# Seven-product form on two unequal parts of the tokens, for every feature tile of both feed-forward layers

**Profiler page.** One profiled execution on the slowest core, in us unless ns is written; L12 is line 12 of the kernel. 1 busy time (PEld: TensorE's weight loads), 2 busy tenths in 40 slices (PEclk: granted clock), 3 DMA queues, 4 the chain that ended last, 5 costly groups with the idle time before them and its releaser, 6 DMA issues.

```text
span 1260.5 us, 18989 instructions; the slowest of 8 cores (1254.4 to 1260.5 us)
## 1 busy us (share of the span) xinstructions
PE 1159.1 (92%) x6429; PEld 590.6 (47%) x6525; DVE 643.2 (51%) x1146; ACT 428.7 (34%) x717; POOL 280.4 (22%) x445
## 2 busy tenths in 40 slices
PE   1699999999998989889979998988999999999997
PEld 1344566654443445435434444544444445664443
DVE  0345677743326879567243366555543347772232
ACT  2353354522314446523101254352223315541111
POOL 2200334311122134320210132322112023330000
PEclk9999999999999999999989999998999999999999
DMA  9994986643369461617999479676994383332322
GB/s 175 211 183 65 158 128 119 114 98 108 107 140 198 123 127 34 118 27 109 156 166 162 70 231 187 107 139 110 165 164 130 84 150 56 56 65 91 109 100 100
DMA packets 44014, 155.70 MB, mean 124 GB/s; under 512 B 5624, under 2 KB 5904, under 8 KB 43920
## 3 DMA queue, kind: packets, MB, share of 16 engines
q0 software_dynamic: 27312, 97.66, 48.3%
q1 hardware_dynamic: 14880, 50.53, 13.0%
q10 hardware_dynamic: 1728, 6.29, 1.3%
HBM read 226.93 MB, written 25.19 MB: 200 GB/s over the span
## 4 chain that ended last, share of the span: by engine, by line
PE 81%; DMA 6%; DVE 4%; ACT 3%; issue 3%; POOL 1%; ACTq 0%; DVEq 0%; SPq 0%; POOLq 0%
PE ps L580 80%; DMA sb_W<-w_all 5%; DMA sb_U<-x_in 2%; PE ps L666 1%; DVE sb_bn L1382 1%; ACT sb_xn L1025 1%; ACT sb_U L1008 0%; DVE sb_Sb L1315 0%; PE ps L792 0%; DVE sb_bn L1352 0%; DVE sb_U L1396 0%; POOL sb_W L1463 0%; ACT sb_xn L1047 0%; ACT sb_U L1047 0%; POOL sb_ssq L1474 0%
## 5 line engine op out<-in xcount | busy, mean ns | idle before, releaser
L580 PE MATMUL ps<-sb_hT,sb_W 128*128 128x512 bf16 (+1 forms) x2046 | 441.7, 367 | 10.1 <-DMA sb_W<-w_all 4.4
L580 PEld LDWEIGHTS ps<-sb_hT,sb_W 128*128 128x128 bf16 x2088 | 203.7, 99 | 216.8 <-issue 16.9
L580 PE MATMUL ps<-sb_W,sb_U 128*128 128x512 bf16 x1222 | 271.1, 379 | 1.4
L580 PEld LDWEIGHTS ps<-sb_W,sb_U 128*128 128x128 bf16 x1248 | 121.6, 98 | 144.3
L1463 POOL DMA_DIRECT2D sb_W<-w_all x186 | 102.0, 557 | 382.9 <-PE ps L580 372.8
L580 PE MATMUL ps<-sb_W,sb_hT 128*128 128x512 bf16 x748 | 174.2, 387 | 12.8 <-DVE sb_U L1213 3.5
L580 PEld LDWEIGHTS ps<-sb_W,sb_hT 128*128 128x128 bf16 x768 | 75.1, 100 | 102.0 <-issue 21.5
L580 PE MATMUL ps<-sb_U,sb_W 128*128 128x512 bf16 (+1 forms) x476 | 109.3, 374 | 9.9 <-DVE sb_modc L1140 6.3
L945 ACT ACTIVATE sb_junk<-ps 128x1024 bf16<-128x1024 f32 x35 | 35.8, 1023 | 194.4 <-PE ps L580 194.4
L1199 DVE SCALAR_TENSOR_TENSOR sb_t<-ps,sb_ssq,sb_RG 128x1024 f32<-128x1024 f32 x24 | 30.8, 1284 | 122.8 <-POOL sb_ssq L1474 122.8
L1471 POOL TENSOR_SCALAR sb_ssq<-sb_ssq 128x1 f32<-128x1 f32 x72 | 18.4, 255 | 321.0 <-ACT sb_junk L945 207.9
(11 more groups left out here) (187 smaller groups left out, 1290.3 us busy)
## 6 DMA issues: line engine op xcount, KB each, us to landing
sb_W<-w_all POOLq DMA_DIRECT2D x186, 512.0 KB, 12.1
xs<-sb_xb SPq DMA_DIRECT2D x24, 512.0 KB, 3.9
sb_xb<-xs SPq DMA_DIRECT2D x24, 512.0 KB, 4.4
sb_U<-x_in SPq DMA_DIRECT2D x12, 512.0 KB, 17.0
sb_xb<-x_in SPq DMA_DIRECT2D x12, 512.0 KB, 5.8
y_out<-sb_xb SPq DMA_DIRECT2D x11, 512.0 KB, 2.9
st_out<-sb_Sb ACTq DMA_DIRECT2D x6, 512.0 KB, 9.3
st_out<-sb_Sa ACTq DMA_DIRECT2D x5, 512.0 KB, 10.0
```

The lines of the kernel that those rows point to most:

```text
L580: ins = pe.matmul(out, lhsT=lhsT, rhs=rhs, start=start, stop=stop, skip_group_check=again)
```

**Old kernel.**

| what | us |
|---|---|
| time, median of 2 runs | 1263.56 (1261.95 to 1265.16) |
| the profiled execution's own time | 1262.09 |
| span of its slowest core (core 0) | 1260.5 |
| spans of the other cores | 1254.4 to 1260.4 |
| TensorE busy | 1159.1 (92%) |
| VectorE busy | 643.2 (51%) |
| ScalarE busy | 428.7 (34%) |
| GpSimd busy | 280.4 (22%) |

**Computes.**

```python
def _swiglu(h, w1, w2):
    a, b = jnp.split(h @ w1, 2, axis=-1)
    return (jax.nn.silu(a) * b) @ w2

def _layer(x, mod, ...):
    hh = _rms(x, g_norm[0]) * (1 + mo(1)) + mo(0)
    x = x + 0.5 * mo(2) * _rms(_swiglu(hh, w_ffn1_in, w_ffn1_out), g_norm[1])
    hh = _rms(x, g_norm[2]) * (1 + mo(4)) + mo(3)
    y, Sf, Sb = _mixer(hh, ...)
    x = x + mo(5) * _rms(y, g_norm[3])
    hh = _rms(x, g_norm[4]) * (1 + mo(7)) + mo(6)
    x = x + 0.5 * mo(8) * _rms(_swiglu(hh, w_ffn2_in, w_ffn2_out), g_norm[5])
    return x, Sf, Sb
```

**Modification.** In each feed-forward layer the tokens are in two parts, each with halves of its own. Layer 0 keeps two parts of 768 tokens (halves of 384). Layer 2 has a part of 1024 (halves of 512) and one of 512 (halves of 256). In layer 0, tiles 0 to 7 are plain on part 0 only (two tiles of 384 tokens) and take the seven-product form on part 1. In layer 2, tiles 0 to 3 are plain on part 0 and take the form on part 1; tiles 4 to 10 take it on both parts, part 0 of all seven first, while the mixer's last blocks are finished. A run of steps in which the tile changes at each step has new weight sums at each step. Tiles past these are done as before, part 0 and then part 1.

```diff
-FIRST7 = {0: 8, 2: 11}
+HALVES = {0: ((0, 384), (768, 384)), 2: ((0, 512), (1024, 256))}
+GROUPS = {0: ((0, 3), (3, 6), (6, 8), (8, 12)), 1: ((0, 4), (4, 8), (8, 12)), 2: ((0, 4), (4, 8), (8, 12))}
+STEPS7 = {0: [(j, 1) for j in range(8)] + [(j, p) for j in range(8, NJ) for p in range(2)],
+          2: [(j, 0) for j in range(4, 11)] + [(j, 1) for j in range(4, 11)] + [(j, 1) for j in range(4)] + [(j, p) for j in range(11, NJ) for p in range(2)]}
...
+def visits7(L):
+
+    out = []
+    for n, (j, p) in enumerate(STEPS7[L]):
+        if out and out[-1][0] == j:
+            out[-1][2] = n
+        else:
+            out.append([j, n, n])
+    return out
```

```diff
-    for i, (j, t) in enumerate([(j, 0) for j in range(5)] + [(j, 1) for j in range(5)] + [(j, t) for j in range(5, 8) for t in range(2)]):
+    for i, (j, t) in enumerate([(0, 0), (1, 0), (0, 1), (1, 1)] + [(j, t) for j in range(2, 8) for t in range(2)]):
...
     for n in range(steps7(0)):
         on("seven", 0, n)
         j, p = group7(0, n)
-        if p and j in (9, 13):
-            on("ada", 3 if j == 9 else 4)
-        if p and j in (10, 14):
-            on("mt", 3 if j == 10 else 4)
+        if n in (3, 13, 21):
+            on("ada", {3: 2, 13: 3, 21: 4}[n])
+        if n in (15, 23):
+            on("mt", 3 if n == 15 else 4)
+        if 1 <= n < 5:
+            on("tsum", 0, 0, n - 1)
...
             on("sp", G, e, t)
+            if G == 0 and i in (4, 10):
+                on("ada", 5 if i == 4 else 6)
...
-            if G == 0 and e < 4:
-                on("ada", 5 + e)
-            if G == 0 and e in (2, 3):
-                on("mt", 4 + e)
+            if G == 0 and e == 2:
+                on("ada", 7)
+            if G == 0 and e in (0, 4):
+                on("mt", 6 if e == 0 else 7)
+            if G == 1 and e >= 4:
+                on("tsum", 2, 0, e - 4)
+        if G == 1:
+            on("ssum", 2, 0)
+            on("ssum", 2, 1)
...
-    for j in range(7):
-        if j < 4:
-            on("W", 1, 8 + j)
...
-        on("hid", 2, 4 + j, 0)
-        if j >= 3:
-            on("T", 2, 5 + j)
...
-        on("hid", 2, 4 + j, 1)
-    for i, j in enumerate([4 + i for i in range(7)] + [0, 1, 2, 3]):
-        on("hid", 2, j, 2)
...
+    for n in range(steps7(2)):
+        if n < 4:
+            on("W", 1, 8 + n)
+        on("seven", 2, n)
+        if n < 4:
+            on("post", 1, 8 + n)
+        if 2 <= n < 6:
+            on("sq", 2, 6 + n)
+            on("pre", 2, 6 + n)
+        if 3 <= n < 7:
+            on("T", 2, 5 + n)
+        if n == 6:
+            for q in range(4):
+                on("mod", 2, 2, q)
+            for k in range(4):
+                on("tsum", 2, 1, k)
+        if n == 24:
+            on("ada", 8)
```

```diff
+            def bank7(L, n, which):
+
+                if L == 2 and n < 7:
+                    return {"X": n % 2, "Y": 3, "Z": 2}[which]
+                return {"X": n % 3, "Y": 3 + n % 2, "Z": 5 + n % 2}[which]
...
-                mm(ps[:, bank, 0:384], left(k), right(k), start and k == 0, k == 3, *(names if k == 3 else []), again=not start)
+                mm(ps[:, bank, 0:w_], left(k), right(k), start and k == 0, k == 3, *(names if k == 3 else []), again=not start)
...
-                j, p = group7(L, n)
-                if p == 0 and FIRST7[L] < j < NJ - 1:
-                    ssum(L, j + 1)
+                vv = visit7(L, n)
+                if 0 < vv < len(visits7(L)) - 1 and visits7(L)[vv][1] == n:
+                    ssum(L, vv + 1)
```

In layer 2 the fourth weight sum goes to a buffer of its own, since the slot is used again for the second part. The gelu of `vs` in the mixer alternates among three buffers instead of two:

```diff
-        VS = [sgl, r_t]
+        def VS_(cidx):
+
+            return (sgl, RB[:], r_t)[cidx % 8 % 3]
...
-                free = ("vn", cidx - 2) if cidx - 2 >= first else ("rg", last - 1 + cidx % 2)
+                free = {0: ("rg", last - 1), 1: ("vn", 7) if G else ("y_read", 0, 11), 2: ("rg", last)}.get(cidx - first, ("vn", cidx - 3))
```

More of the change, by code:

```diff
@@ L162, in order @@
     on("setup")
-    for c in range(4):
+    for c in range(3):
         on("sq", 0, c)
@@ L177, in order @@
     on("mod", 0, 0, 3)
-    for c in range(4, 8):
+    for c in range(3, 6):
         on("sq", 0, c)
         on("pre", 0, c)
-    for i, (j, t) in enumerate([(j, 0) for j in range(5)] + [(j, 1) for j in range(5)] + [(j, t) for j in range(5, 8) for t in range(2)]):
+    for i, (j, t) in enumerate([(0, 0), (1, 0), (0, 1), (1, 1)] + [(j, t) for j in range(2, 8) for t in range(2)]):
+        if i == 0:
+            on("T", 0, 3)
+            on("T", 0, 4)
         on("hid", 0, j, t)
-        if i < 4:
-            on("T", 0, i + 4)
-        if i == 3:
+        if i == 0:
+            on("T", 0, 5)
             for q in range(4):
                 on("mod", 0, 1, q)
[L188 to L193, removed]
+        if 1 <= i < 7:
+            on("sq", 0, i + 5)
+            on("pre", 0, i + 5)
+        if 3 <= i < 9:
+            on("T", 0, i + 3)
+        if i == 5:
             for q in range(4):
                 on("mod", 0, 2, q)
+        if i == 9:
+            for q in range(4):
+                on("mod", 0, 3, q)
+            for k in range(4):
+                on("tsum", 0, 1, k)
+            on("ssum", 0, 0)
+        if i == 10:
             on("tab")
@@ L198, in order @@
             on("rs")
[L199 to L205, removed]
+            on("ssum", 0, 1)
     for n in range(steps7(0)):
@@ L582, in mm, with feat @@
                     ins.then_inc(*m.up("pe_sum", *names))
-            def feat(group, b, before, wname, c0, rhs, ready, last, *names):
+            def feat(group, b, before, wname, c0, rhs, ready, last, *names, width=512):
                 for k in range(8):
@@ L598, in toks @@
                     w = W(nm)
[L599 removed]
+                    for x in m.need("pe", *before, ("w", nm), ("hm", 1, group_of(1, cidx), 7)):
                         pe.wait_ge(*x)
@@ L645, in ada @@
             def ada(r):
-                b, before = banks.take(("ada_ps", r), ("adar", r)) if r < 3 or r > 4 else banks.give(7, 1, ("ada_ps", r), ("adar", r))
+                b, before = banks.take(("ada_ps", r), ("adar", r)) if r in (2, 5, 6, 7) else banks.give(7, 1, ("ada_ps", r), ("adar", r))
                 for k in range(8):
@@ L659, in T @@
                 group = ("T_ps", L, cidx)
-                b, before = banks.give(banks.at(("T_ps", 1, 5)), 1, group, ("hT", 1, 7)) if (L, cidx) == (1, 7) else banks.take(group, ("hT", L, cidx))
+                if (L, cidx) == (1, 7):
+                    b, before = banks.give(banks.at(("T_ps", 1, 5)), 1, group, ("hT", 1, 7))
+                elif L == 2 and cidx >= 8:
+                    b, before = banks.give(4 + cidx % 2, 1, group, ("hT", 2, cidx))
+                else:
+                    b, before = banks.take(group, ("hT", L, cidx))
                 out = ps[:, b, :].bitcast(BF16)
@@ L702, in seven @@
+                done = [slots.free(slot7(L, n))] if lasts7(L)[j] == n else []
+                product(L, n, bank7(L, n, "X"), (), half4(L, n, 1, 1), lambda k: right[:, k, :], [("c22", L, n), ("tsum", L, p, 2)], False, ("P4", L, n), *done)
             def seven(L, n):
                 j, p = group7(L, n)
[L704 to L712, removed]
@@ L713, in seven @@
-                product(bx, (), lambda k: S2[:, k, :], lambda k: T2[:, k, :], [("ssum", L, j, 1), ("tsum", L, p, 1), ("r1", L, n)], False, ("P6", L, n))
+                vv = visit7(L, n)
+                S1, S2, S4 = (ssum_(L, vv, i) for i in range(3))
+                S3 = ssum_(L, vv, 3) if L == 2 else None
+                T1, T2, T3 = tsum_(L, p, 0), tsum_(L, p, 1), tsum_(L, p, 3)
+                tokens = [("hm", L, g, 7) for g in range(len(GROUPS[L]))][(-2 if L == 0 else -1) if p else 0:None if p else -1]
@@ new lines, in seven @@
+                bx, before = banks.give(bank7(L, n, "X"), 1, ("X", L, n), ("hlo", L, n))
+                product(L, n, bx, before, half4(L, n, 0, 0), tok4(L, n, 0, 0), [("w", slot7(L, n)), *tokens], True, ("P1", L, n))
+                bz, before = banks.give(bank7(L, n, "Z"), 1, ("Z", L, n), ("c11", L, n))
+                product(L, n, bz, before, half4(L, n, 0, 1), tok4(L, n, 1, 0), [], True, ("P2", L, n))
+                by, before = banks.give(bank7(L, n, "Y"), 1, ("Y", L, n), ("c12", L, n))
@@ L980, in last7 @@
                 s12(L, steps7(L) - 1)
-                junk_by[0] = ("hhi", L, steps7(L) - 1)
+                if L == 0:
+                    junk_by[0] = ("hhi", L, steps7(L) - 1)
             def K(G, cidx):
@@ L1173, in mod @@
             def mod(L, g, q):
-                gs = slice(512 * g, 512 * g + 512)
-                s = 1 if g == 2 else 0
+                lo, hi = GROUPS[L][g]
+                gs = slice(128 * lo, 128 * hi)
+                s = 1 if lo >= 8 else 0
                 for k in (2 * q, 2 * q + 1):
                     o_ = 8 * (k % 2) + 2 * q + s
-                    for w in m.need("dve", ("hT", L, 4 * g + 3), ("modc", L, q)):
+                    for w in m.need("dve", ("hT", L, hi - 1), ("modc", L, q)):
```

(44 more changed lines are left out.)

198 lines of the change are left out of this document (108 added, 90 removed).

**Outcome.** The edit cost 1.8% of the run time.

The changed kernel took 1287.61 us (median of 9 runs) against 1263.17 us before (8 runs on the same chip). The ratio is 1.0183, with a 95% interval of 1.0164 to 1.0202, so it is slower by about 23 us.

The account below looks back on a forecast made before the run. The prediction took TensorE to bound the kernel nearly everywhere. Its terms, -5 +3 -6 +8 +6 +3 +1 -11 -1.5 -1, summed to -3.5 us; it took 1259 us, losses being partly hidden, with a range of 1240 to 1275.

Parts of the forecast that it names:

- The start and the first layer: Start and layer 0: seven-product form on half of eight tiles' tokens -5, token differences +3, smaller first token group -1 us.
- The post and norm work among the wide steps: Last layer, 1024-token steps: post and norm work among them was to cost +3 us.
- The eleven narrow steps: Last layer, eleven 512-token parts: 3.47 us plain, 3.0 on paper, some 4.2 with the chain of new weight sums; +8 us.
- What bounds the kernel: Nearly the whole kernel: TensorE bounds it, at 217 ns per 512-wide matmul, 161 at 384, an estimated 107 at 256.
- The 6 us that the wide steps' fewer matmuls were to save: Last layer, seven 1024-token parts: each drops from 6.94 us (32 matmuls) to 6.07 (28), together -6 us.
- The wait for VectorE's scaling of the last 512 tokens: Last layer, before the first narrow step: eviction, eight scalings and token sums no longer hide behind plain products; +6 us.
- the token differences in the steps: First layer: four steps also carry a token difference on VectorE, which then has more than 4.5 us of work; about +3.
- The mixer: Mixer's gates: spreading the modulation rows ends a wait for weights, about -11 us; third gelu buffer -1.5 us.
- the third gelu buffer: A further gelu buffer was to give 1.5 us.
- 12 us more in the last layer: Last layer's terms together: wide steps -6, narrow steps +8, wait before them +6, post and norm work +3, later pairs +1.
- The way named as the strongest to the other side: 256-wide steps at 5 us, idle time lowering the clock, gates' weights still late, half of 11 us returning: about 1274 us.

**Why the prediction was wrong.**

**The main cause.** The changed kernel is 1.8% slower because in the last layer's tiles 0 to 10 every step of the seven-product form needs new weight sums, and TensorE waits for them. In the steps on 512 tokens one step took 4.61 us instead of the 3.06 us of its matmuls. The loop is the product P3, the addition that takes it, the first sum on VectorE, two sums of 1.39 and 1.33 us on GpSimd, the next P3. In the seven steps on 1024 tokens the same GpSimd sums stand ahead of the norms' little operations, and the stretch took 73.6 us instead of 62.6. With the sums left out the kernel took 1263.0 us against 1287.6. With the sums computed and not waited for, the narrow step took 3.1 us, so latency and no lack of engine time makes the loss. With the last layer put back alone the ratio to the kernel before was 0.9986 instead of 1.0183.

**The steps of the forecast that failed.** The forecast added up to 3.5 us less, and the two traces differ by 24.9 us more. Three terms make up the miss. The start and the first layer, forecast to gain 3 us, lost 12.6 in the traces of the slowest cores and about 10 between two kernels that differ in little else. The post and norm work among the wide steps, put at 3 us, cost 11. The eleven narrow steps, put at 8 us, cost 14.6. The forecast saw the chain of sums, but only as a price of 0.7 us a step, and not what it does to the norms.

**What bounds the kernel: right.** TensorE's matmuls set the pace, at 217 and 161 ns for 512 and 384 columns; 256 columns took 3.06 us / 28 = 109 ns against the 107 estimated.

**The narrow steps, forecast at 4.2 us and +8 in all: the right mechanism, too small.** The forecast named the chain as it is (the addition, VectorE's first sum, two on GpSimd, gaps), but counted it 0.4 us short: GpSimd's second sum took 1.33 us here, not the 1.15 of the step that was read, and all the rest of the loop, gaps included, 4.62 - 1.39 - 1.33 = 1.9 us and not 4.2 - 1.39 - 1.15 = 1.7. Against 38.1 us of plain products, measured by putting them back, the eleven steps took 52.7: +14.6. Of these, ten times 4.61 - 3.47 is 11.4 us; the other 3 are the first step, which took 6.6 us at a granted clock of 0.56 after TensorE had stood idle for 4.88 us.

**The wide steps among post and norm work, forecast at +3: wrong in size.** Leaving the GpSimd sums out gave back 11 us. The forecast gave no reason for its 3 us. What it missed is an order: GpSimd does its queue in order, so 2.5 us of sums come before a norm factor of 0.8 us, VectorE waits in order for that factor (3.24 us), and the addition that TensorE needs stands behind it. The longest wait of TensorE was 4.30 us. That it is this order and not the sums' length is read from the trace; no run changed the order alone. The 6 us that the wide steps' fewer matmuls were to save are there: without the sums this stretch took 62.6 us with about 5 us of waiting, against 63.6 us in the kernel before (101.7 less the 38.1 of its plain products on the last 512 tokens). The wait for VectorE's scaling of the last 512 tokens before the first narrow step, forecast with its token sums at 6 us, was 4.9 us for the scaling, and then 0.3.

**The first layer, forecast at -3 with the start: wrong in sign, and the largest miss.** On the slowest cores it took 8.1 us longer and began 4.5 us later; as a mean over the eight cores the two are 10.5 us together. Two kernels that both have the moved rows and the last layer of before, one with the first layer as before and one as changed, took 1253.5 and 1263.6 us, which says the same. The later begin is in the trace. The last matmuls of the first modulation rows wait for their transfer until 43.47 us, 3.7 us later than before, and the first product now stands behind two more transposes, which wait 3.2 and 0.3 us for normalized tokens. Before, it waited 4.44 us for weights of its own. The kernel before, then the kernel after:

```profile
39.77 0.57 PE L580 MATMUL ps<-sb_cT,sb_W 128*128 128x2 bf16 x16 [3.29 <-DMA sb_W<-w_all]
...
43.47 0.56 PE L637 MATMUL ps<-sb_cT,sb_W 128*128 128x2 bf16 x16 [4.54 <-DMA sb_W<-w_all]
```

TensorE's waits from 44 to 150 us in the kernel after (the largest):

```profile
PE ps L728 <- DVE sb_xn L1250: 6.7, 5, 3.2
PE ps L637 <- ACT sb_tmp L1029: 6.4, 1, 6.4
PE ps L637 <- DVE sb_Sfbf L1331: 1.8, 2, 1.0
PE ps L637 <- DVE sb_junk L1331: 1.6, 2, 0.8
```

The 6.4 us are a gate's silu on ScalarE, behind the exponentials of the decay tables; these waited 8.0 us for VectorE, which did four token differences of 0.96 us for the last part first. In the kernel before they waited 3.97 us and TensorE, on plain products of 512 columns, waited 0.56 us. In the 7 us behind this wait the granted clock was 0.72. The 3.4 us of the last two lines are the token differences in the steps, as forecast (+3). Which of these makes how much of the first layer's loss was not tried in a run.

**The mixer, forecast at -12.5: right.** It took 14.1 us less on the slowest cores and 12.3 as a mean over the eight. Moving the rows in the kernel before, and nothing else, gave 1253.2 and 1253.9 us, about 11 less, and 10.4 us less in this stage. The 1.9 us left are near the 1.5 forecast for the third gelu buffer, which no run tried alone. The weights' arrival was the cause: the window from 630 to 660 us went from 21.4 us of TensorE at a clock of 0.89 to 30.0 at 1.00, that is to the full 2.4 GHz.

**The sum.** Forecast was 12 us more in the last layer, 3 less at the start and in the first layer, 12.5 less in the mixer. Measured in the two traces were +26.3, +12.6 and -14.1. The way named as the strongest to the other side was narrow steps at 5 us whose idle time lowers the clock, and late weights. Only a part of it happened: the steps took 4.61 us, the clock stayed at 1.00 in all but the first of them, and the weights came in time.

**What to carry to other kernels.**

A product form that saves matmuls by sums of weights has a second price beside the engines' load: the time from one product through every engine that must act before the same product of the next step can start. That includes what only stands ahead in a queue, as here the addition ahead of VectorE's sums. Compare that loop with one step before narrowing the step, and count it with the engine that is slowest per operation. Where an engine runs its queue in order, look at which short operation stands behind the new long ones, and who waits for it; and time each part of a composed change alone, as here a gain of 11 us lay hidden under losses of 10 and 25 us.

**What the runs showed of the hardware.**

- VectorE's operations with both inputs in SBUF can take longer beside GpSimd's: the 128x256 multiply took 0.72 us with GpSimd's sums running and 0.42 without them, and a 128x1536 token difference 1.91 us against 0.96. Yet the additions with one operand in PSUM kept their 0.42, and VectorE's second weight sum, begun 0.05 us before GpSimd's first, kept its 0.43. The Trainium skill's GPSIMD Engine Reference (Specifications) has the SBUF interfaces as shared with VectorE, with contention for instructions with two SBUF inputs; the traces agree for the first two, with 0.72 against 0.42 us.
- How much slower follows the other engine's operation. In a narrow step the multiply ended 0.28 us after GpSimd's first sum (1035.52 against 1035.24 us), and a slowed token difference 0.82 us after one (119.87 against 119.05). GpSimd's second sum, begun while the multiply still ran, took 1.33 us where one in a wide step took 1.15. So the contention can be read as some 0.2 us of the narrow steps' loop; no run took it apart. It was not the cause of the loss, as the step of 3.1 us had the same contention.
- TensorE's clock did not fall in ten steps of 4.61 us with waits of 0.94 and 0.30 us each (granted clock 1.00). It was 0.56 in the step behind a wait of 4.88 us.
- At 256 columns 28 matmuls took 3.06 us, or 109 ns each, so the weight loads stay hidden behind products of that width: 280 loads were 27.0 us busy beside 30.5 us of matmuls without an idle moment. The Trainium skill's page VectorE: DVE Perf Modes (The TRN2 errata) has a matmul as 6 cycles plus its columns, but at least 60, at 2.4 GHz, which gives an estimate of 109 ns at 256; the runs agree.
